# Hybrid decoder step: channel tiles 0 and 1 of the gated recurrence folded into the common loop, and the one-column sigmoids dropped

### What is the reference?

```python
def rglru_block(x, p, i, conv_prev, h_prev):
    h = rmsnorm(x, p["norm_a_g"][i])
    proj = jnp.einsum("btd,de->bte", h, p["w_a_in"][i])
    gate_branch, rec = proj[..., :D_RNN], proj[..., D_RNN:]
    xc, conv_new = causal_dwconv(rec, conv_prev, p["conv_a_w"][i], p["conv_a_b"][i])
    gates = jnp.einsum("btnc,ncg->btng", xc.reshape(bsz, t, N_LRU_BLOCKS, LRU_BLOCK),
                       p["w_a_gate"][i]) + p["b_a_gate"][i]
    gates = jax.nn.sigmoid(gates.astype(jnp.float32))
    ...
    log_a = LRU_C * r * jax.nn.log_sigmoid(p["lru_lambda"][i].astype(jnp.float32))
    a = jnp.exp(log_a)
    b = jnp.sqrt(-jnp.expm1(2.0 * log_a)) * ig * xc.astype(jnp.float32)
    hs, h_last = linear_recurrence(a, b, h_prev.astype(jnp.float32))
    y = hs.astype(x.dtype) * jax.nn.gelu(gate_branch, approximate=True)
    return x + jnp.einsum("btr,rd->btd", y, p["w_a_out"][i]), conv_new, h_last
```

### Which lines change?

ScalarE's and VectorE's programs for the gated recurrence lose their unrolled head: tiles 0 and 1 now run in the loop of the others. On ScalarE `coefficients(0)` and `branch(0)` now stand ahead of `gate_sigmoids(1)`, and the weights of job 5 are split behind `gate_tanh(1)`; on VectorE `rec_in(2)` and `conv(2)` now stand behind `state(0)` and `branch_y(0)`. `branch(n)` loses an activation of one column with Sigmoid whose output nothing reads. TensorE's program, the arithmetic and the buffers stay.

```diff
             def branch(n):
                 act.wait_ge(acc_read, branch_job(n) + 1)
                 nc.scalar.activation(U[:, n % 2, :], U[:, n % 2, :], ACT.Gelu_apprx_tanh).then_inc(br_gelu, 1)
-                if 0 < n < KT - 1:
-                    nc.scalar.activation(rcol[:, 11:12], rcol[:, 10:11], ACT.Sigmoid)
 
...
             conv_hi(0)
-            gate_sigmoids(0)
-            conv_hi(1)
-            gate_tanh(0)
-            gate_exp(0)
-            hi_weights(act, branch_job(0) + 2)
-            gate_sigmoids(1)
-            hi_weights(act, rec_job(2) + 2)
-            coefficients(0)
-            branch(0)
-            for n in range(1, KT - 1):
-                if n > 1:
-                    gate_sigmoids(n)
+            for n in range(KT - 1):
+                gate_sigmoids(n)
+                if n == 0:
+                    conv_hi(1)
                 gate_tanh(n)
-                if n > 1:
+                if n > 0:
                     hi_weights(act, rec_job(n + 1) + 2)
                 gate_exp(n)
-                conv_hi(n + 1)
+                if n > 0:
+                    conv_hi(n + 1)
                 coefficients(n, branch_job(n) + 2)
                 branch(n)
...
             conv(1)
-            conv_lo(1)
-            complement(0)
-            minus_square(0)
-            i_times_xc(0)
-            branch_in(0)
-            rec_in(2)
-            conv(2)
-            state(0)
-            branch_y(0)
-            for n in range(1, KT - 1):
-                if n > 1:
+            for n in range(KT - 1):
+                if n == 0:
+                    conv_lo(1)
+                    complement(0)
+                    minus_square(0)
+                else:
                     rec_in(n + 1)
                     conv(n + 1)
-                complement(n)
-                minus_square(n)
-                conv_lo(n + 1)
+                    complement(n)
+                    minus_square(n)
+                    conv_lo(n + 1)
                 i_times_xc(n)
                 branch_in(n)
                 state(n)
```

### Where does the old version spend its time?

How to read it: one execution, slowest core, us unless ns; L and a number is a source line. 1 busy time by engine, 2 the same in 40 slices (tenths; PEclk the granted TensorE clock), 3 DMA queues, 4 the chain that set the end, 5 groups by cost and what they waited for, 6 DMA issues and landing times.

```text
span 2845.0 us, 43288 instructions
## 1 busy us (share of the span) xinstructions
PE 2764.6 (97%) x18039; PEld 2693.4 (95%) x18039; DVE 1366.8 (48%) x1841; ACT 836.1 (29%) x1334; POOL 119.1 (4%) x82
## 2 busy tenths in 40 slices
PE   8999999999999999999999999879999999999998
PEld 8999999999999999989888889779999999999998
DVE  6876444344244244455556655554542442442444
ACT  6765221121111112334444444442211110111121
POOL 1000100000000000310000000002000000000000
PEclk9999999999999999999999999899999999999999
DMA  3113111111111111233322323111111111111112
GB/s 134 40 44 99 48 45 42 50 50 37 57 45 40 51 45 40 57 103 83 90 75 63 94 87 98 53 41 50 42 42 54 45 39 54 45 39 53 45 44 78
DMA packets 91342, 166.49 MB, mean 59 GB/s; under 512 B 18066, under 2 KB 55154, under 8 KB 91026
## 3 DMA queue, kind: packets, MB, share of 16 engines
q1 hardware_dynamic: 91154, 163.72, 19.1%
HBM read 141.60 MB, written 13.70 MB: 55 GB/s over the span
## 4 chain that ended last, share of the span: by engine, by line
PE 88%; DVE 4%; issue 4%; ACT 2%; DMA 1%; DVEq 0%; SPq 0%; ACTq 0%
PE psum L339 78%; PE psum L1160 2%; PE psum L1108 2%; PE psum L1132 2%; DVE SB L1565 1%; DMA NF<-nf_scratch 1%; PE psum L1090 1%; DVE PTL L1592 1%; PE psum L1147 1%; ACT PTH L888 0%; DVE X L1648 0%; ACT SB L872 0%; PE psum L958 0%; PE psum L1074 0%; PE psum L960 0%
## 5 line engine op out<-in xcount | busy, mean ns | idle before, releaser
L339 PE MATMUL psum<-XH,WH 128*128 128x352 f32 x2904 | 641.1, 329 | 1.8 <-issue 1.8
L339 PE MATMUL psum<-XH,WL 128*128 128x352 f32 x2904 | 628.2, 324 | 0.0
L339 PE MATMUL psum<-XL,WH 128*128 128x352 f32 x2904 | 627.6, 324 | 0.0
L321 ACT ACTIVATE WH<-WR 128x1024 fp32r<-128x1024 f32 (+2 forms) x217 | 215.4, 993 | 1037.0 <-PE psum L339 1025.1
L339 PEld LDWEIGHTS psum<-XH,WL 128*128 128x128 f32 x2904 | 498.3, 188 | 1.6
L339 PEld LDWEIGHTS psum<-XL,WH 128*128 128x128 f32 x2904 | 493.8, 188 | 1.6
L339 PEld LDWEIGHTS psum<-XH,WH 128*128 128x128 f32 x2904 | 488.7, 189 | 5.0 <-issue 2.3
L1448 DVE TENSOR_TENSOR X<-psum,X 128x1056 f32<-128x1056 f32 x63 | 79.2, 1257 | 371.2 <-PE psum L339 371.2
L330 DVE TENSOR_TENSOR WL<-WR,WH 128x1024 fp32r<-128x1024 f32 (+2 forms) x217 | 246.0, 1134 | 11.7 <-ACT WH L321 11.3
L339 PE MATMUL psum<-FYH,WH 128*128 128x352 f32 x1134 | 245.3, 324 | 0.0
L339 PE MATMUL psum<-FYH,WL 128*128 128x352 f32 x1134 | 244.5, 323 | 0.0
(11 more groups left out here) (228 smaller groups left out, 3266.3 us busy)
## 6 DMA issues: line engine op xcount, KB each, us to landing
WR<-in_wfi SPq DMA_DIRECT2D x96, 512.0 KB, 3.5
WR<-in_wfo SPq DMA_DIRECT2D x64, 384.0 KB, 3.0
WR<-in_wa SPq DMA_DIRECT2D x24, 512.0 KB, 3.6
WR<-in_wqkv SPq DMA_DIRECT2D x24, 512.0 KB, 4.8
X<-in_xT SPq DMA_DIRECT2D x16, 528.0 KB, 5.3
CC<-in_ck SPq DMA_DIRECT2D x128, 64.0 KB, 1.9
NF<-nf_scratch SPq DMA_DIRECT2D x16, 512.0 KB, 4.6
CC<-in_cv SPq DMA_DIRECT2D x128, 64.0 KB, 1.9
```

Of the source, the lines that this page charges most:

```text
L321: nc.scalar.activation(WH[:, par, 0:n], WR[:, par, 0:n], ACT.Copy).then_inc(w_hi, 1)
L339: mm = nc.tensor.matmul(psum[0:m, 3 * slot + c, 0:CH], w, x[:, k, c * CH:(c + 1) * CH], start=(k == 0 and part == 0), stop=(k == nk - 1 an ...
```

### What were the times without the change?

| | |
|---|---|
| time, median of 3 (lowest, highest) | 2846.86 us (2843.89, 2847.09) |
| profiled execution: time, span | 2846.86 us, 2845.0 us |
| busy: PE, PEld | 2764.6 us (97%), 2693.4 us (95%) |
| busy: DVE, ACT, POOL | 1366.8 us (48%), 836.1 us (29%), 119.1 us (4%) |
| chain that ended last | PE 88%, DVE 4%, issue 4%, ACT 2% |

### What was expected?

TensorE was taken to set the time in the gated recurrence of the first 250 us. Stall +6.8, tile 2's wait -2.3, ahead of tile 7 -0.1 sum to +4.4 us: 2846.9 becomes 2851.3 us, range 2846.5 to 2856.

### Did it help?

New time over old: 1.0051, so slower.

The changed kernel took 2859.51 us (median of 5, 2857.04 to 2865.12), the kernel before 2846.86 us (median of 5). The ratio is 1.0051 with a 95% interval of 1.0036 to 1.0065: slower by 12.7 us by the medians, above the range of the prediction (2846.5 to 2856).

What follows compares the result with a forecast made beforehand.

Steps and rivals of the forecast that it cites:

- a new stall of about 6.8 us in job 3: TensorE waits from about 65.5 to 72.3 us for tile 1's second gate bank, behind tile 0's coefficients and gelu: +6.8 us.
- a wait of 2.3 us in tile 2 that goes: Tile 2's sigmoids, no longer behind work of tile 0, are ready on time, so TensorE's wait before 94.17 us goes: -2.3 us.
- 0.1 us less ahead of tile 7: Dropping the one-column sigmoids, 0.2 us each, shortens the path only ahead of tile 7: about -0.1 us.
- nothing at all for the table loads of tiles 2 to 6: The 1.28 us load moves to the next real sigmoid, which waits for its matmul anyway; tiles 3 to 6 keep their rhythm.
- its rival: Load placed behind the semaphore wait: tiles 2 to 6 each stall about 1.1 us more, 2857 us; slower overall given 0.30.
- the clock as a risk: The 6.8 us stall in job 3 may also cost TensorE granted clock; no size given, not in the sum.

### Why was the prediction wrong?

The forecast was 2851.3 us, +4.4 us, in four steps: a new stall of about 6.8 us in job 3, a wait of 2.3 us in tile 2 that goes, 0.1 us less ahead of tile 7, and nothing at all for the table loads of tiles 2 to 6. (A tile is 128 channels. TensorE multiplies its gates in three chunks that use the same two PSUM banks, and a chunk may start only when ScalarE's two sigmoids have read the chunk before.) The kernel took 2859.51 us, +12.7 us, ratio 1.0051.

**Main cause, part one: table loads behind the wait for the matmuls.** The step that failed priced the dropped one-column sigmoids at nothing for tiles 2 to 6: the table load "moves to the next real sigmoid, which waits for its matmul anyway". That reasoned as if a load in front of a sigmoid always ran ahead of the sigmoid's wait. It does so where the sigmoid has one semaphore to wait for, as in tiles 0 and 1. From tile 2 on it has two, and in the built program one of them, the wait on the gate matmuls, is an instruction of its own; the load stands between that instruction and the sigmoid. So the 1.28 us load begins when the matmuls of the first gate chunk end, the two sigmoids end 1.28 us later, and TensorE, which needs their PSUM banks for its second chunk, stands for 0.98 us and starts anew. Each of tiles 3 to 6 took 27.43 us instead of 26.17, and tile 2 lost as much: 5 x 1.27 = 6.3 us. Taking out only the one-column sigmoids cost tiles 3 to 6 the same 5.1 us (2853.22 us against 2846.73). Putting them back into the new order, or exchanging the two waits in the source so that the load stands behind the scan's long-fulfilled wait alone, took the loss away alike (2853.45 and 2853.63 us). The one-column sigmoid was no idle instruction: standing ahead of the wait, it pulled the load ahead of it too.

The Trainium skill (ScalarE: Activation LUTs, "Step-by-step: what each stage is for") says that the compiler places the load right before the ACTIVATE that needs it; the built programs here agree, and show what follows when one of that ACTIVATE's waits is an instruction of its own: the load comes behind it.

The prediction had named this very outcome, a load behind the wait, as its rival, at about 1.1 us a tile (measured: 1.27) and 2857 us. It gave it too little weight, and its range ended at 2856 us, below this rival's own time, although the source shows two `wait_ge` in a row ahead of that sigmoid and only one ahead of those whose loads the trace had shown to run early. That was evidence against carrying their behaviour over.

**Main cause, part two: the order.** Here the mechanism was right. ScalarE runs the coefficients and the gelu of tile 0 first, and tile 1's sigmoids end late. The stall was forecast at 6.8 us and measured at 6.62. But the job of projections into which tile 1's gate chunks are woven (job 3) ended 8.5 us late, so the term was mis-sized: 1.9 us follow the stall. About 0.3 us of them is the restart (at full clock a wait of 0.98 us cost its tile 1.27 us, and one of 2.28 us was worth 2.53), and the remaining 1.6 us are spent at a granted clock of 0.50, with matmuls 0.29 us apart instead of 0.16. The prediction named the clock as a risk and left it out of the sum. The row it took for that risk, 32 to 38 us at 0.75, has TensorE busy in all 6.00 us; it shows a lower clock, but no stall ahead of it. With tile 1's sigmoids moved ahead of tile 0's gelu, the stall was 4.2 us; the clock fell as well and 1.8 us came on top.

The Trainium skill (TensorE: Matmul & The Clock Gate, "What's actually happening") puts it so: "the default state is throttled, and activity releases the throttle." By that rule the trace agrees: 0.50 granted from 72 to 75 us, behind the idle stretch, and 1.00 again from 78 to 84 us, with TensorE busy throughout.

**The wait of tile 2.** It went, as forecast. With its restart it was worth 2.5 us rather than 2.3, as the new order with the one-column sigmoids kept shows (26.18 instead of 28.71 us); in the changed kernel half of that was eaten by the late table load (27.43 us).

**Ahead of tile 7.** Forecast -0.1 us, measured -0.15 us. With the one-column sigmoids kept in the new order it is -0.07 us too, so what dropping them gave there is under 0.1 us and not resolved. Its sigmoid stands behind four copies on ScalarE, by which time the matmuls were done, so the place of the load costs nothing there.

**The sum.** +8.5 (stall, restart, clock) - 2.5 (tile 2's wait) + 6.3 (five table loads) - 0.15 = +12.2 us of stage time, against +12.7 us by the medians. Order alone: +6.2 us in the stage, 2853.45 us. One-column sigmoids alone taken out: +6.4 us in the stage, 2853.22 us, of which 1.4 are clock lost behind tile 2's old wait in that execution. Their sum is not +12.2, as tile 2's load is late only where the new order has taken that old wait away.

### What carries over to other kernels?

Before a table load is called free because its activation waits anyway, count that activation's semaphores: with two, look in the built program or the trace at which of them stands ahead of the load, and see that it is the one fulfilled early (here by the order of two lines), or let an activation ahead of both waits fetch the table. A small instruction whose output nobody reads can be there for its side effect, which is seen in the timeline and not in its 0.2 us. A stall of TensorE costs its length, a restart, and, where the clock falls, matmuls at half clock behind it: of 6.6 and 4.2 us here another 1.9 and 1.8 us.

### What did the runs show that was not expected?

- A table load can stand behind a semaphore wait that the source wrote for the activation: in the changed kernel ScalarE was idle for 17.6 us ahead of five loads, 3.5 us the longest. The profile's wait rows name the load, though the wait is a separate instruction ahead of it.
- A wait of 2.28 us left the granted clock at 1.00 in one execution, and one of 2.19 us at the same place in another had 0.57 over the next 4 us, at a price of 1.5 us. The length of the gap alone did not decide it; what did is open. The Trainium skill calls the number of matmuls that run cold "run-variable" (TensorE: Matmul & The Clock Gate, "What's actually happening"), of one kernel run several times, at its start. Here there is one traced execution of each of two kernels, so no run here shows it.
- A switch of tables took 1.31 us from the end of one activation to the start of the next where nothing was waited for (gelu of tile 0 in the changed kernel: start 69.07, length 1.08; the load at 70.17, the sigmoid at 71.46). The Trainium skill (ScalarE: Activation LUTs, "What ACT_TABLE_LOAD costs") has the same 1283 ns for the load and adds about 1380 ns of drain to every switch; in these traces no such gap precedes or follows the load.
